# Attention ahead of the spatial branch, and the attention's bias read from two rows of SBUF

## The chip, the cores and the metric

The kernel runs on the 8 cores of one Trainium2 chip. Each core computes 128 of the 1024 tokens and all of them run the same program on their own inputs; no core waits for another. The metric is the device time of the slowest core, in microseconds (us); lower is better. A core has five engines, each with its own instruction queue: PE (TensorE, matrix products into PSUM), ACT (ScalarE), DVE (VectorE), POOL (GpSimd) and SP (SyncE, which here only issues DMAs). An engine takes its instructions strictly in order, so an instruction that waits for a semaphore holds up all that stand behind it on that engine.

## The reference

One layer of a streaming encoder. One projection of the normalised input feeds three branches; their outputs, each times SiLU of its gate, are concatenated, projected back and added to x.

```python
h = _rmsnorm(x, norm_g[l])
proj = jnp.einsum('bsd,de->bse', h, w_in[l])                 # 2048 -> 5120
ua, va, ga, q, k, v, gb, xc, gc = jnp.split(proj, pts, axis=-1)
ya = _spatial_gating(ua, va, a_ln_g[l], a_ln_b[l], a_w_s[l], a_b_s[l])
yb = _swa_sink_attention(q, k, v, b_sinks[l], rel_bias)
yc = _multiscale_pool(xc, c_w_pool[l], c_scale[l])
mix = jnp.concatenate([ya * jax.nn.silu(ga), yb * jax.nn.silu(gb), yc * jax.nn.silu(gc)], axis=-1)
x = x + jnp.einsum('bse,ed->bsd', mix, w_out[l])
return _rmsnorm(x, final_g)
```

The spatial branch applies gelu to u and v, a layer norm to v, and mixes v over blocks of 128 tokens. The attention has 16 heads of 64 over windows of 128 keys, a sink logit for each head, and a bias that depends on the distance of key and query alone:

```python
buckets = _t5_buckets(kj - (WIN_CHUNKS - 1) * CHUNK - qi)
bias = jnp.transpose(rel_bias.astype(jnp.float32)[buckets], (2, 0, 1))
logits = logits + bias.reshape(B_KV_HEADS, B_GQA, CHUNK, BAND)[None, None]
```

The pooling branch takes trailing means of xc over 2, 4, 8 and 16 tokens, less the token, and maps each channel group. All data are 32-bit floats.

## The kernel before

**Steps.** The weights come in 56 steps of 1 MB: 40 for the projection (ten groups of 512 columns, four steps each, one for each 512 rows) and 16 for the output projection (four groups of 512 columns, four chunks of rows each). STEPS is written out by hand: the projection groups in the order of PROJECTIONS, then the output groups o0, o1 and o2 chunk by chunk of the mixed rows, then o3. MIX_QUARTERS is the order of those chunks. A name with a group, such as last_step("q0"), is the number of the group's last step.

**How a step runs.** SP loads step n into one of six buffers w_raw (load_w); from step 6 on it waits until the low half of step n - 6 is made. ACT copies the data to w_hi, rounded to the format of TensorE (split_hi); DVE makes the rest, w_lo = w_raw - w_hi (split_lo); there are four buffers of each. PE multiplies: high by high, high by low and low by high, twelve products of 128x512 in a step of a token group (token_step). ACT and DVE split three steps ahead of PE (AHEAD). Steps 0 to 15 and the last five come in two pieces, the first and the very last in four.

**What stands between the steps.** Every engine runs the same loop over the steps and, at the numbers written down in tables (SCORES_AT, AT_SWAP, AT_GELU, AT_SGU, AT_SILU, AT_MIX, AT_POOL_MAP, AT_MIX_TURN), does the work of the branches. PE does the work of number n after step n, ACT and DVE do theirs of number J ahead of splitting step J + 3. For each of the four pieces of the attention, of four heads each: scores (PE), softmax_scores (DVE, bias added here, one to two steps later), exponentials (ACT), turn_probs (PE), copy_probs (ACT), values (PE); attended_out (DVE) closes two pieces at a time. turn_mix (PE), mix_high (ACT) and mix_low (DVE) turn one chunk of the gated branches into the operand of the output steps.

**The bias.** bias_table (PE, behind step 0) multiplies the bucket table by a one-hot matrix and gets, for each of 192 distances, the bias of the 16 heads; copy_table (ACT) puts it into table_sb, 96 partitions by 2 by 16. POOL writes it by two small DMAs to rel_table in DRAM. SP, behind the load of step AT_BIAS, waits for that and reads it back in two DMAs, one for each half of the heads: 64 partitions, each a window of 4 KB that starts 32 bytes after the one before, so that the windows overlap. POOL then makes a masked copy of the bias, for which the first softmax waits.

**POOL's queue**, in order: constants, the two DMAs of the table, sum_squares (the sum over channels for the first norm), the sinks of pieces 0 and 1, pool_rows_of_x (the pooling of xc), the mask of the spatial weights, the bias, the layer norm of va, the scale of the pooling map, the sinks of pieces 2 and 3, the DMA of final_g, and the products of the attention with its gates.

## Time and profile before

| | |
|---|---|
| median of the runs shown | 218.49 us (2 runs, 212.24 and 224.73) |
| the profiled execution | 212.24 us |
| its span on the slowest core (core 4), first to last instruction | 210.5 us |
| busy share of that span: PE, DVE, ACT, POOL | 91%, 82%, 72%, 31% |
| moved by DMA | 63.43 MB, a mean of 301 GB/s |

The profile is that of one execution on its slowest core. Busy means that an instruction ran; matrix products are pipelined, so a busy PE is not PE at its peak. The trace gives for every instruction its start, its length and, where the engine stood idle ahead of it, what ended the idle time. A load's landing is seen where ACT, which had waited for it, starts to copy it. The DMA share is the mean busy share of the core's 16 DMA engines.

### The profile page before, as it was taken

The numbers are of one execution on the slowest core, as the hardware profiler recorded it, in microseconds if no ns is written. First come the engines' busy times: TensorE is split into PE (matmuls) and PEld (weight loads), VectorE is DVE, ScalarE is ACT, GpSimd is POOL, SyncE is SP. The second block draws the span as 40 slices with busy tenths as digits, with TensorE's granted clock in tenths as the row PEclk, the third lists the DMA queues.
The fourth block names the chain that finished last, engine by engine and source line by source line (L and its number), as shares of the span: only waits on it lengthen the run. The fifth ranks groups of instructions, "written<-read, shape, count | busy, mean of one in ns | idle before, by whom it ended". The sixth has DMA issues, their size and how long they took to land.

```text
span 210.5 us, 2737 instructions; the slowest of 8 cores (207.2 to 210.5 us)
## 1 busy us (share of the span) xinstructions
PE 191.5 (91%) x1026; PEld 159.6 (76%) x1026; DVE 173.6 (82%) x147; ACT 150.6 (72%) x181; POOL 64.5 (31%) x45
## 2 busy tenths in 40 slices
PE   7779999957999999988899979998999999999970
PEld 7779999945888888655678757776777888888850
DVE  1568776999999999548797999976899959999952
ACT  5559875867687684466769998839959497866732
POOL 1040300892059993069910010010400320420420
PEclk9789999996999999999999999999999999999995
DMA  5999999999999999999999999999999999996005
GB/s 107 283 322 349 327 316 322 339 311 305 339 335 345 338 323 334 262 381 316 335 322 353 344 321 312 328 352 324 357 325 352 341 333 315 332 314 228 15 0 199
DMA packets 13711, 63.43 MB, mean 301 GB/s; under 512 B 1745, under 2 KB 2049, under 8 KB 9217
## 3 DMA queue, kind: packets, MB, share of 16 engines
q1 hardware_dynamic: 13408, 63.18, 91.5%
q8 instruction: 8, 0.13, 0.2%
q10 hardware_dynamic: 194, 0.05, 0.1%
q14 instruction: 5, 0.04, 0.1%
q0 software_dynamic: 96, 0.02, 0.1%
HBM read 62.19 MB, written 1.06 MB: 301 GB/s over the span
## 4 chain that ended last, share of the span: by engine, by line
DMA 35%; PE 27%; DVE 23%; ACT 7%; issue 3%; SPq 2%; ACTq 0%; DVEq 0%
DMA w_raw<-w_dram 35%; DVE w_lo L611 19%; PE quad L816 7%; PE quad L817 7%; PE quad L821 7%; ACT w_hi L417 5%; SPq L265 1%; PE rest L816 1%; PE rest L817 1%; PE rest L821 1%; PE rest L980 1%; DVE kv_t L632 1%; ACT logits L461 1%; ACT L461 1%; PE quad L939 1%
## 5 line engine op out<-in xcount | busy, mean ns | idle before, releaser
L611 DVE TENSOR_TENSOR w_lo<-w_raw,w_hi 128x1024 fp32r<-128x1024 f32 (+2 forms) x81 | 144.3, 1820 | 25.0 <-ACT w_hi L417 24.8
L417 ACT ACTIVATE w_hi<-w_raw 128x1024 fp32r<-128x1024 f32 (+2 forms) x81 | 110.7, 1384 | 38.6 <-DMA w_raw<-w_dram 36.5
L816 PE MATMUL rest<-w_hi,x_split 128*128 128x512 f32 x128 | 52.4, 410 | 4.5 <-DVE kv_t L627 3.9
L817 PE MATMUL rest<-w_hi,x_split 128*128 128x512 f32 x128 | 50.7, 396 | 0.0
L821 PE MATMUL rest<-w_lo,x_split 128*128 128x512 f32 x128 | 36.6, 398 | 2.3 <-DVE w_lo L611 2.3
L816 PEld LDWEIGHTS rest<-w_hi,x_split 128*128 128x128 f32 x128 | 24.4, 190 | 10.3 <-DVE kv_t L627 4.1
L821 PEld LDWEIGHTS rest<-w_lo,x_split 128*128 128x128 f32 x128 | 24.0, 191 | 9.2 <-DVE w_lo L611 4.3
L817 PEld LDWEIGHTS rest<-w_hi,x_split 128*128 128x128 f32 x128 | 24.5, 191 | 4.7
L816 PE MATMUL quad<-w_hi,mix_hi 128*128 128x512 f32 x64 | 25.4, 397 | 0.0
L817 PE MATMUL quad<-w_hi,mix_lo 128*128 128x512 f32 x64 | 25.0, 390 | 0.0
L821 PE MATMUL quad<-w_lo,mix_hi 128*128 128x512 f32 x64 | 18.3, 390 | 0.0
L798 PE MATMUL rest<-x_split,w_hi 128*128 128x384 f32 x64 | 14.4, 365 | 2.7 <-ACT w_hi L417 2.7
L821 PEld LDWEIGHTS quad<-w_lo,mix_hi 128*128 128x128 f32 x64 | 12.0, 188 | 2.6
L816 PEld LDWEIGHTS quad<-w_hi,mix_hi 128*128 128x128 f32 x64 | 12.0, 188 | 2.5
L798 PEld LDWEIGHTS rest<-x_split,w_hi 128*128 128x128 f32 x64 | 11.6, 203 | 3.1 <-issue 3.1
L817 PEld LDWEIGHTS quad<-w_hi,mix_lo 128*128 128x128 f32 x64 | 12.0, 188 | 2.4
L390 POOL TENSOR_TENSOR mix_b<-mix_b,attended 128x512 f32<-128x512 f32 x2 | 5.5, 2744 | 25.5 <-DVE attended L661 14.9
L315 POOL TENSOR_TENSOR x_square<-x_square 128x768 f32<-128x768 f32 x3 | 7.3, 2418 | 13.9 <-issue 13.7
L798 PE MATMUL quad<-x_split,w_hi 128*128 128x288 f32 x64 | 10.3, 303 | 0.0
L603 DVE SCALAR_TENSOR_TENSOR x_split<-x_raw,consts_sb,x_split 128x192 fp32r<-128x192 f32 x16 | 5.9, 414 | 5.0 <-ACT x_split L407 5.0
L805 PEld LDWEIGHTS rest<-x_split,w_lo 128*128 128x128 f32 x64 | 9.2, 203 | 0.3 <-DVE w_lo L611 0.2
L805 PE MATMUL rest<-x_split,w_lo 128*128 128x192 f32 x64 | 9.1, 282 | 0.0
(128 smaller groups left out, 190.1 us busy)
## 6 DMA issues: line engine op xcount, KB each, us to landing
w_raw<-w_dram SPq DMA_DIRECT2D x35, 1024.0 KB, 13.9
w_raw<-w_dram SPq DMA_DIRECT2D x38, 512.0 KB, 14.8
w_raw<-w_dram SPq DMA_DIRECT2D x8, 256.0 KB, 9.2
x_raw<-x_t_dram SPq DMA_DIRECT2D x3, 384.0 KB, 10.2
out_dram<-y SPq DMA_DIRECT2D x4, 256.0 KB, 2.5
x_own_sb<-x_own_dram SPq DMA_DIRECT2D x1, 768.0 KB, 12.9
maps_sb<-maps_dram SPq DMA_DIRECT2D x1, 512.0 KB, 11.9
bias<-rel_table SPq DMA_DIRECT2D x2, 256.0 KB, 13.8
```

The lines of the kernel that those rows point to most:

```text
L265: sp.dma_start(w_raw[n % RAW_SLOTS][:, at], piece).then_inc(w_loaded[n % RAW_SLOTS][part], 16)
L315: settle(pool.tensor_tensor(x_square[:, 0:4, :], x_square[:, 0:4, :], x_square[:, 4 * c:4 * c + 4, :], ALU.add))
L390: pool.tensor_tensor(mix[i][:], mix[i][:], attended[:, half, :], ALU.mult).then_inc(mixed[i], 1)
L417: sc.activation(w_hi[n % SPLIT_SLOTS][:, at], w_raw[n % RAW_SLOTS][:, at], ACT.Copy).then_inc(hi_done, 1)
L461: sc.activation(part, part, ACT.Exp, bias=minus_max[:, m, b:b + 1], accum_out=row_sum[:, m, b:b + 1]).then_inc(exp_done, 1)
L603: ve.scalar_tensor_tensor(out=x_split[:, k, 1, :], in0=x_raw[:, k, :], scalar=norm_g_sb[:, k:k + 1], in1=x_split[:, k, 0, :].bitcast(F32), ...
L611: ve.tensor_tensor(w_lo[n % SPLIT_SLOTS][:, at], w_raw[n % RAW_SLOTS][:, at], w_hi[n % SPLIT_SLOTS][:, at].bitcast(F32), ALU.subtract).the ...
L798: pe.matmul(banks[:, t, 0:2 * span], w_hi[n % SPLIT_SLOTS][:, at], x_split[:, kt, :, first_token:SPAN], start=kt == 0, stop=False)
L805: mm = pe.matmul(banks[:, t, 0:span], w_lo[n % SPLIT_SLOTS][:, at], x_split[:, kt, 0, first_token:SPAN], start=False, stop=kt == KT - 1)
L816: pe.matmul(bank, high(kt), hi, start=kt == 0 and not begun, stop=False)
L817: pe.matmul(bank, low(kt), hi, start=False, stop=False)
L821: mm = pe.matmul(bank, high(kt), w_lo[n % SPLIT_SLOTS][:, G * k:G * k + G], start=False, stop=kt == KT - 1)
```

## The change

Three things are changed.

1. The order of the projection groups. q0 and q1 come right behind kv and xc, so the attention begins at step 15 instead of 23; va and ua follow, then gb0 and gb1, then ga and gc. In the output steps the two attention chunks (b0, b1) come first, then a, then c. The tables of step numbers follow. Since the PSUM banks are used in another order, va, ua and gb0 are now copied out of PSUM first (evict) and gelu and SiLU are applied to them in SBUF later; ga, gc and gb1 get their SiLU straight from PSUM.
2. The path of the bias. The table in DRAM is gone. SP, behind the load of step 7, gathers table_sb by four DMAs into two rows of SBUF, table_row, 6 KB in partition 0 and 6 KB in partition 64. Behind the load of step 11 it waits for them and reads the 64 overlapping windows of each half out of that one partition, SBUF to SBUF, into the same places as before.
3. POOL's queue. The bias now stands ahead of pool_rows_of_x; the sinks of pieces 2 and 3, the scale of the map and the DMA of final_g stand ahead of the layer norm.

The diff, cut to its core:

```diff
-PROJECTIONS = ("kv", "xc", "va", "ua", "q0", "q1", "ga", "gc", "gb0", "gb1")
-MIX_QUARTERS = ("a", "c", "b0", "b1")
+PROJECTIONS = ("kv", "xc", "q0", "q1", "va", "ua", "gb0", "gb1", "ga", "gc")
+MIX_QUARTERS = ("b0", "b1", "a", "c")
...
-AT_GELU = (last_step("va") + 1, last_step("ua") + 1)
-AT_LN = AT_GELU[1] + 1
-AT_SGU = AT_LN + 9
-SCORES_AT = (23, 26, 29, 32)
+SCORES_AT = (15, 18, 21, 24)
...
-AT_MIX_TURN = (38, 39, 42, 45)
-AT_MAPS, AT_BIAS, AT_OWN = 20, 22, 36
+AT_GELU = SCORES_AT[3] + TO_EXP + 1
+AT_LN = AT_GELU + 2
+AT_SWAP = (25, 30)
+AT_SGU = 36
+AT_SILU = (AT_LN + 1, AT_LN + 2, last_step("ga") + 1, last_step("gc") + 1)
+AT_MIX = (AT_SILU[2] + 2, AT_SILU[3] + 1)
+AT_POOL_MAP = 39
+AT_MIX_TURN = (36, 37, 39, 42)
+AT_BIAS, AT_MAPS, AT_OWN = 11, 22, 36
...
+        table_row = place("table_row", [P, REL * HEADS // 2], offset=at_logits)
...
                 load_w(n)
+                if n == AT_BIAS - 4:
+                    sp.wait_ge(table_copied, 1)
+                    for t in range(2):
+                        for i in range(2):
+                            half = slice(REL // 2 * HEADS // 2 * i, REL // 2 * HEADS // 2 * (i + 1))
+                            sp.dma_start(table_row[CHUNK * t:CHUNK * t + 1, half].rearrange("p (x m) -> p x m", x=REL // 2),
+                                         table_sb[:, i, HEADS // 2 * t:HEADS // 2 * t + HEADS // 2]).then_inc(table_stored, 16)
...
                 if n == AT_BIAS:
-                    sp.wait_ge(table_stored, 16 * 2)
+                    sp.wait_ge(table_stored, 16 * 4)
                     for t in range(2):
-                        sp.dma_start(bias[CHUNK * t:CHUNK * t + CHUNK, 1, :, :].rearrange("p s m -> p (s m)"),
-                                     bass.AP(table.tensor, REL * (HEADS // 2) * t, [[HEADS // 2, CHUNK], [1, P * HEADS // 2]])
+                        row = table_row[CHUNK * t:CHUNK * t + 1, :]
+                        windows = bass.AP(row.tensor, CHUNK * t * REL * (HEADS // 2),
+                                          [[REL * (HEADS // 2), 1], [HEADS // 2, CHUNK], [1, P * HEADS // 2]])
+                        sp.dma_start(bias[CHUNK * t:CHUNK * t + CHUNK, 1, :, :].rearrange("p s m -> p (s m)"), windows
                                      ).then_inc(bias_loaded, 16)
...
-            pool.wait_ge(table_copied, 1)
-            for t in range(2):
-                pool.dma_start(table[t].rearrange("(i x) m -> x i m", i=2),
-                               table_sb[:, :, HEADS // 2 * t:HEADS // 2 * t + HEADS // 2]).then_inc(table_stored, 16)
...
             sum_squares()
-
             pool.wait_ge(consts_loaded, 16)
+            pool.wait_ge(bias_loaded, 16 * 2)
             for m in range(2):
                 set_sinks(m)
...
-            def gelu(name, tile, done):
+            def gelu(i, tile, done):
+                sc.wait_ge(early_copied, i + 1)
+                sc.activation(tile[:], tile[:], ACT.Gelu).then_inc(done, 1)
...
-                if i not in MIX_B:
-                    sc.wait_ge(early_copied, i + 1)
+                if name == "gb0":
+                    sc.wait_ge(early_copied, 3)
                     sc.activation(mix[i][:], mix[i][:], ACT.Silu).then_inc(gated[i], 1)
                 else:
+                    sc.wait_ge(map_scaled, 1)
                     sc.wait_ge(step_done, last_step(name) + 1)
...
             def pool_map():
                 pe.wait_ge(map_scaled, 1)
-                pe.wait_ge(attended_done, 1)
+                pe.wait_ge(mix_lo_done, 2)
```

How the change moves instructions, at three places. In these rows w_raw_50 to w_raw_55 are the six load buffers (step n goes into number 50 + n mod 6).

SP's queue before, loads of steps 20 to 23; the bias (two DMAs out of DRAM) stands behind the load of step 22:

```order
L265 DMA w_raw_52<-w_dram 128x2048
L285 DMA maps_sb<-maps_dram 128x1024
L265 DMA w_raw_53<-w_dram 128x2048
L265 DMA w_raw_54<-w_dram 128x2048
L289 DMA bias<-rel_table 64x1024 x2
L265 DMA w_raw_55<-w_dram 128x2048
```

SP's queue now, loads of steps 7 to 12 (two DMAs each):

```order
L265 DMA w_raw_51<-w_dram 128x1024 x2
L289 DMA table_row<-table_sb 1x96x8 x4
L265 DMA w_raw_52<-w_dram 128x1024 x2
L265 DMA w_raw_53<-w_dram 128x1024 x2
L265 DMA w_raw_54<-w_dram 128x1024 x2
L265 DMA w_raw_55<-w_dram 128x1024 x2
L299 DMA bias<-table_row 64x1x1024 x2
L265 DMA w_raw_50<-w_dram 128x1024 x2
```

The bias has moved eleven loads forward, and the four DMAs of the gather stand four loads ahead of it.

POOL's queue before, from the end of the pooling of xc (xc_t) to the layer norm of va, with the semaphores that each instruction waits for:

```order
L331 TENSOR_TENSOR xc_t<-pool_b,xc_t 128x2x128 [waits pool_settled]
L361 MEMSET maps_sb 64x4x64 [waits late_loaded,pool_settled]
L365 TENSOR_SCALAR bias<-bias,consts_sb 128x512 [waits bias_loaded,consts_set]
L366 COPY bias<-bias 128x512
L370 TENSOR_SCALAR va<-va,rstd_ln,shift_ln 128x512 [waits ln_inv,bias_ready]
```

POOL's queue now, from the end of the sum of squares (x_square) to the beginning of the pooling:

```order
L326 TENSOR_TENSOR x_square<-x_square 128x192 [waits pool_settled]
L343 COPY logits_67<-consts_sb 128x4 [waits bias_loaded,consts_loaded]
L343 COPY logits_68<-consts_sb 128x4
L364 TENSOR_SCALAR bias<-bias,consts_sb 128x512 [waits sink_set]
L365 COPY bias<-bias 128x512
L332 TENSOR_TENSOR xc_t<-xc_t,rstd_row 128x576 [waits rstd_done,xc_summed,bias_ready]
L336 TENSOR_TENSOR pool_a<-xc_t 128x4x143 [waits pool_settled]
```

The two bias operations have moved from behind the pooling to ahead of it, and the wait for the bias with them.

PE's queue before, around the last turn of a chunk of the mix (mix_b_81), between output steps 45 and 46 (w_lo_61 belongs to step 45, w_hi_58 to step 46):

```order
L821 MATMUL quad<-w_lo_61,mix_hi 128x512 [waits lo_done]
L821 MATMUL quad<-w_lo_61,mix_hi 128x512 x3
L980 MATMUL rest<-ident,mix_b_81 128x128 [waits mix_lo_done,mixed_b1]
L980 MATMUL rest<-ident,mix_b_81 128x128 x3
L816 MATMUL quad<-w_hi_58,mix_hi 128x512 [waits hi_done,mix_lo_done]
```

PE's queue now, around the last turn (mix_c), between output steps 42 and 43:

```order
L826 MATMUL quad<-w_lo_62,mix_hi 128x512 [waits lo_done]
L826 MATMUL quad<-w_lo_62,mix_hi 128x512 x3
L985 MATMUL rest<-ident,mix_c 128x128 [waits mix_lo_done,mixed_c]
L985 MATMUL rest<-ident,mix_c 128x128 x3
L821 MATMUL quad<-w_hi_59,mix_hi 128x512 [waits hi_done,mix_lo_done]
```

The last chunk is now the one of the pooling branch, and its turn stands three steps earlier.

## Rows read from the trace of the kernel before

**Rows 1.** the page, the span in 40 equal slices of 5.26 us

```profile
PEclk9789999996999999999999999999999999999995
DMA  5999999999999999999999999999999999996005
GB/s 107 283 322 349 327 316 322 339 311 305 339 335 345 338 323 334 262 381 316 335 322 353 344 321 312 328 352 324 357 325 352 341 333 315 332 314 228 15 0 199
```

**Rows 2.** waits: engine, line, waited for: us in total, times, longest

```profile
ACT w_hi L417 <- DMA w_raw<-w_dram: 36.5, 43, 3.7
```

**Rows 3.** busy time by stretch; behind the comma PEclk, DMA share, GB/s

```profile
84.89:93.32 8.43, 7.31 (x33) 5.22 (x32) 4.59 (x2) 4.41 (x4) 2.08 (x1) 1.00 1.00 319
93.32:127.58 34.26, 31.58 (x158) 23.77 (x157) 28.97 (x20) 27.93 (x35) 13.54 (x8) 1.00 1.00 333
196.80:205.00 8.20, 7.06 (x32) 5.51 (x30) 5.93 (x9) 3.48 (x10) 3.87 (x3) 1.00 0.00 0
206.50:208.50 2.00, 0.00 (x0) 0.00 (x0) 0.00 (x0) 0.10 (x1) 0.00 (x0) 0.50 0.95 354
```

**Rows 4.** timeline of PE, its last product: start, length, instruction

```profile
203.47 0.39 PE L821 MATMUL quad<-w_lo,mix_hi 128*128 128x512 f32 x1
```

**Rows 5.** timeline of ACT, high halves (steps 11, 21, 23, 34)

```profile
50.75 1.06 ACT L417 ACTIVATE w_hi<-w_raw 128x1024 fp32r<-128x1024 f32 x1 [0.42 <-DMA w_raw<-w_dram]
...
84.89 1.92 ACT L417 ACTIVATE w_hi<-w_raw 128x2048 fp32r<-128x2048 f32 x1 [3.53 <-DMA w_raw<-w_dram]
...
93.32 1.91 ACT L417 ACTIVATE w_hi<-w_raw 128x2048 fp32r<-128x2048 f32 x1 [2.07 <-DMA w_raw<-w_dram]
...
127.58 1.92 ACT L417 ACTIVATE w_hi<-w_raw 128x2048 fp32r<-128x2048 f32 x1 [0.90 <-DMA w_raw<-w_dram]
```

**Rows 6.** timeline of PE, first products of steps 11 and 12

```profile
59.13 0.39 PE L816 MATMUL rest<-w_hi,x_split 128*128 128x512 f32 x1
...
61.85 0.39 PE L816 MATMUL rest<-w_hi,x_split 128*128 128x512 f32 x1
```

**Rows 7.** timeline of DVE, one low half

```profile
138.54 2.28 DVE L611 TENSOR_TENSOR w_lo<-w_raw,w_hi 128x2048 fp32r<-128x2048 f32 x1
```

**Rows 8.** DMA issues: count, KB each, median us to landing

```profile
w_raw<-w_dram SPq DMA_DIRECT2D x35, 1024.0 KB, 13.9
...
consts_sb<-consts_dram ACTq DMA_DIRECT2D x1, 14.5 KB, 3.1
```

**Rows 9.** timeline of POOL

```profile
22.00 1.63 POOL L350 DMA_DIRECT2D rel_table<-table_sb  x2 [6.67 <-ACT table_sb L435]
...
60.08 2.20 POOL L323 TENSOR_TENSOR xc_t<-xc_t,rstd_row 128x576 f32<-128x576 f32 x1 [11.58 <-DVE rstd_row L620]
...
77.57 2.67 POOL L331 TENSOR_TENSOR xc_t<-pool_b,xc_t 128x256 f32<-128x256 f32 x1
...
91.24 3.22 POOL L365 TENSOR_SCALAR bias<-bias,consts_sb 128x512 f32<-128x512 f32 x1 [9.92 <-DMA bias<-rel_table]
...
95.13 2.90 POOL L370 TENSOR_SCALAR va<-va,rstd_ln,shift_ln 128x512 f32<-128x512 f32 x1
...
101.41 1.29 POOL L372 TENSOR_TENSOR va<-va,rows_sb 128x512 f32<-128x512 f32 x1
```

**Rows 10.** groups of POOL's instructions: count, busy us, mean ns, idle before

```profile
L390 POOL TENSOR_TENSOR mix_b<-mix_b,attended 128x512 f32<-128x512 f32 x2 | 5.5, 2744 | 25.5 <-DVE attended L661 14.9 <-ACT mix_b L499 10.5
```

**Rows 11.** the chain that ended last, in order of time: start, length

```profile
149.91 0.62 PE quad L939 x16
150.52 0.58 PE quad L925 x4
...
160.78 0.62 PE quad L939 x16
```

**Rows 12.** timeline of ACT, high halves of the last step's four pieces

```profile
195.82 2.18 ACT L417 ACTIVATE w_hi<-w_raw 128x512 fp32r<-128x512 f32 x4
```

**Rows 13.** timeline of DVE, low halves of the last step's four pieces

```profile
197.58 4.24 DVE L611 TENSOR_TENSOR w_lo<-w_raw,w_hi 128x512 fp32r<-128x512 f32 x4
```

More of the change, by code:

```diff
@@ L156, in build @@
         at_mix = top[0]
-        mix = {name: place(f"mix_{name}", [P, G]) for name in ("a", "c", "b0", "b1")}
+        mix = {name: place(f"mix_{name}", [P, G]) for name in ("a", "c", "b1", "b0")}
         mix = [mix[name] for name in MIX_QUARTERS]
@@ L358, in _ @@
             pool.wait_ge(sink_set, 2)
+            pool.tensor_scalar(bias[:, 0, CHUNK:P, :], bias[:, 1, CHUNK:P, :], mask_sb, None, ALU.add).then_inc(bias_ready, 1)
+            pool.tensor_copy(bias[:, 0, 0:CHUNK, :], bias[:, 1, 0:CHUNK, :]).then_inc(bias_ready, 1)
+            pool.wait_ge(bias_ready, 2)
             pool_rows_of_x()
+            for m in range(2, PIECES):
+                pool.wait_ge(exp_done, 4 * (m - 1))
+                set_sinks(m)
+            pool.wait_ge(sink_set, PIECES)
             pool.wait_ge(late_loaded, 16)
@@ L558, in _ @@
                         exponentials(m)
-                for name, tile in (("ga", mix[MIX_A]), ("gc", mix[MIX_C])):
+                for name, tile in (("va", va), ("ua", ua), ("gb0", mix[MIX_B[0]])):
                     if J == last_step(name) + 1:
                         evict(name, tile)
-                if J == AT_GELU[0]:
-                    gelu("va", va, va_done)
-                if J == AT_GELU[1]:
-                    gelu("ua", ua, ua_done)
+                if J == AT_GELU:
+                    gelu(0, va, va_done)
+                if J == AT_GELU + 1:
+                    gelu(1, ua, ua_done)
                 if J == AT_LN:
@@ L1034, in weight_steps @@
                "xc": span(4096, G), "gb0": four(3072, 0), "gb1": four(3072, 4), "ga": span(1024, G), "gc": span(4608, G)}
-    mixed_rows = (span(0, G), span(1536, G), four(512, 0), four(512, 4))
+    mixed_rows = (four(512, 0), four(512, 4), span(0, G), span(1536, G))
     steps = []
```

69 lines of the change are left out of this document (27 added, 42 removed).

## The prediction

> **What bounds the kernel now.** I read the slices of the page first. The DMA row stands at 9 from the second slice to the thirty-sixth, at 305 to 381 GB/s but for two slices of 262 and 283, and falls to nothing only in slices 38 and 39 [rows 1]. So the core's DMA engines are busy from the first weights to the last, and what they carry is the weight steps, 1 MB each. The waits say the same from the other side: ScalarE, which makes the high half of each step, waited 36.5 us in 43 pieces for weights to land, the largest sum of any engine's waits [rows 2]. Next comes what lies between the last landing and the end. The DMA share is 0.00 from 196.8 us on [rows 3], and TensorE ends its last product at 203.47 + 0.39 = 203.9 us [rows 4]. TensorE therefore trails the loads by 7.1 us at the end. From there to the end of the span (210.5) are 6.6 us of root, scaling and stores, and the execution took 212.24 us, 1.7 more than the span. So the time is: end of loading 196.8, plus lag 7.1, plus tail 6.6, plus 1.7 outside the span.
>
> Two paces matter. Weight steps landed 3.11 us apart: the high halves of steps 23 and 34 start as their data land, at 93.32 and 127.58, eleven steps in 34.26 us [rows 5]. TensorE alone needs 2.72 us for a step: step 11 begins at 59.13 and step 12 at 61.85 [rows 6]. So TensorE gains 0.39 us a step on the loads wherever nothing else stops it, and a load that takes longer is never made good, since the loads have no slack of their own.
>
> **The change part by part.** *The bias load.* It stays on SyncE's queue, two DMAs of 64 rows of 4 KB. Only its source moves, from DRAM to one partition (0 for the first half, 64 for the second), and its place, from behind load 22 to behind load 11. What it costs today is read from the landings around it. Step 21 lands at 84.89 and step 23 at 93.32 [rows 5]; two steps and both halves of the bias took 8.43 us, two steps alone take 6.22, so the bias holds the queue for 2.2 us. That goes.
>
> What comes in its place the trace does not show: no DMA reads one partition from many engines at once. From below, the nearest row is the store of the output, which also reads SBUF: 354 GB/s over 16 engines at a share of 0.95 [rows 3]. 512 KB at that rate are 1.5 us. From above, take one engine of that store. 354 / (16 x 0.95) is 23.3 GB/s, and each of its rows of 2 KB comes out of one partition, so 23.3 GB/s out of one partition are shown. If the partition gives no more than that to all 16 engines together, each half takes 262,144 B / 23.3 GB/s = 11.25 us, and both 22.5 us, one after the other, since they stand in the same queue. I take 22.5. The rows that read a partition through another door are far slower still: ScalarE takes 1.92 us for 8 KB of each partition, which is 4.3 GB/s [rows 5], and VectorE 2.28 us for two inputs of 8 KB, 7.2 GB/s [rows 7]. A price of 1.5 us would need a partition that yields 354 GB/s, fifteen times the best rate that any row here has out of one. The store reaches that sum by reading 128 partitions. Nothing excludes a worse price, with 16 engines disturbing each other on one row; twice 22.5 is my outer end.
>
> The Trainium skill, "SBUF — State Buffer", section "Door 1: The DMA port swizzle", states that DMA bandwidth follows the number of SBUF ports that the partitions reach, and that partitions 0 to 3 lie on one port and were measured at 27.6 GB/s. By an estimate from that page each half would take 9.5 us and both 19.0; the time would then be 3.5 us below my sum. No run here shows it yet.
>
> *The gather.* Four DMAs of 96 pieces of 32 bytes replace two small ones that GpSimd issued. They go behind load 7. From below they cost nothing, being 12 KB in all. From above, a small load on a nearly empty queue, consts_sb, landed 3.1 us after its issue [rows 8]. In a full queue that latency lies beside other packets, so I take 0.5 us. SyncE waits for the gather ahead of the bias, behind load 11. Queued behind that wait are load 12 and all later ones. A load lands 13.9 us after its issue [rows 8], some four steps deep, so a few us of late issue leave the engines fed. Nothing for this wait. If that cover were gone it would cost what is left of the gather's landing, up to 3.1 us.
>
> *GpSimd.* Two DMA issues at 22.00 (1.63 us) go; GpSimd has nothing to do then, so nothing is gained. The two bias operations (91.24 to 95.13) now stand ahead of the pooling of x (60.08 to 80.24), and GpSimd waits for the bias ahead of both [rows 9]. Queued behind that wait is the pooling, about 20 us, and behind that the sinks of pieces 2 and 3. With load 11 landing at about 50.8 [rows 5], the bias lands at 50.8 + 0.5 + 22.5 = 73.8, the bias is ready at about 78 and the pooling done at about 98. The first softmax stands on VectorE behind the low half of step 18. Step 12 lands at 73.8 + 3.1 = 76.9, and step 18 six paces later, at 95.6: 17 us to spare. Piece 2 needs its sink after step 24 (114): 16 us to spare. Both are covered; without cover each would be paid in full, since VectorE's low halves stand behind the softmax and free the slots for loads.
>
> *The new order of stages.* The 40 projection and 16 output steps keep their weights, bytes and products. ScalarE gets one copy more, gelu now works from SBUF, and its waits for loads cover that. The mixing of the first two chunks now hangs on GpSimd: normalising va takes 7.5 us (95.13 to 102.7) [rows 9] and each gate product 2.7 [rows 10], in all 12.9 us between step 31's statistics and step 37's turn, against six paces of 3.11. That is tight but fits with a lag as today. What is gained is at the end. Of the attention, two value products (0.62 us each) and one turn of probabilities (0.58) stand behind step 36 now [rows 11] and move ahead of it, while the spatial product (about 0.6) comes behind it: 1.2 us less TensorE work after step 36. The last turn of mix stands behind step 42 instead of 45: three more steps in which TensorE gains 0.39 us, 1.2 us. So the lag at the end falls from 7.1 to 4.7. It can't fall below what the last quarter of a step needs: 2.18 / 4 for its high half [rows 12], 4.24 / 4 for its low half [rows 13], and three products, 2.3 us in all. It may also stay at 7.1.
>
> *Sum.* Loading ends at 196.8 - 2.2 + 22.5 + 0.5 = 217.6. Lag 4.7, tail 6.6, outside 1.7: 230.6 us, against the 212.24 of the profiled execution (8.7% more). The runs shown were 212.24 and 224.73, median 218.49; the sum is made against the first, and stands 5.5% above that median.
>
> **The rivals.**
>
> *The partition serves all 16 engines (not slower).* If a partition's row is read as fast as any, the bias costs 1.5 us. Loading ends at 196.8 - 2.2 + 1.5 + 0.5 = 196.6, and the time is 209.6 us, 1.2% less than before. For it speaks that the bias row is read in pieces of 4 KB, contiguous, and that nothing in the trace shows a partition saturated. Against it speak the rates per partition above. It decides from a price of 8.4 us, 62 GB/s out of one partition: below that the time stays under 216.5, within 2%. With the lag at its floor of 2.3 it would be 207.2, just faster by over 2%.
> The Trainium skill, "DMA: Bandwidth & Descriptors", section "Where 436 GB/s comes from", says that the fabric binds an SBUF to SBUF transfer, at 435 GB/s. By that rule the bias would cost an estimated 1.2 us, and this rival would win by 0.3 us more. The store's 354 GB/s agree with the rule for 128 partitions; of one partition no row here speaks.
>
> *The halves overlap.* They read different partitions. If engines that finish early with the first half pull the second beside it, both take 11.25 us, and the time is 219.3 us, 3.3% more. Against it: all 16 engines carry four rows of each half in the same order.
>
> *The engines disturb each other.* At twice the price, 253 us.
>
> *A new wait on GpSimd* takes the place of the old ones: the turn behind step 36 comes 2 to 3 us late. TensorE would win that back in the 19 steps behind it (19 x 0.39 = 7.4), so it moves the lag within 2.3 to 7.1 and has no case of its own.
>
> **How the numbers follow.** The forecast has 0.68, with its own range from 222 (bias 17 us, lag 2.3) to 234 (bias 22.5, lag 7.1, a gather of 1.5). The rival without a price has 0.22, between 207 and 212. The overlap has 0.06, the disturbance 0.04. To hold eight in ten the range must reach the second case: 209 to 234, which leaves out its fast end, the disturbance and tails of the forecast. Two per cent (4.2 us) is about what a measurement of this kernel can tell from no change. Faster by more needs no price and the lag at its floor: 0.06. Within: the rest of that rival and some overlap, 0.17. Slower: 0.77.
>
> **What would show it.** In the changed profile each half of the bias should hold the queue for about 11 us: slices of 25 GB/s or little more between about 51 and 74 us, with the DMA row still at 9. TensorE should stand still from the end of step 11, near 62, to about 75. The granted clock fell to 6 tenths after the wait ahead of step 8, in slice 10 [rows 1], and should fall there again. From step 12 on the paces should be as before, and loading end near 217. The forecast is wrong if the slices there stay above 100 GB/s. It is also wrong in its second term if TensorE ends more than 8 or less than 2 us after the last load.

## The result, and the profile after

The changed kernel takes 214.37 us (median), against 212.57 us for the kernel before in runs on the same chip: a ratio of 1.0076, 95% interval [1.0057, 1.0094]. (The medians are over all runs; the ratio leaves out those in which one half of the cores showed a lower granted clock than the other.) It is slower by 0.8%: within the 2% that I had called no change, though the interval stays above 1, and far from the 8.7% that I had forecast.

The profiled execution of the changed kernel took 214.37 us, with a span of 212.6 on its slowest core (core 2). Its slices, 5.3 us each (PEclk, DMA share, GB/s):

```profile
PEclk9999999999979999999999999999999999999995
DMA  6999999999999999999999999999999999996005
GB/s 119 278 328 318 323 344 345 283 317 201 285 387 291 323 339 334 324 348 342 338 341 331 336 342 337 337 338 345 299 319 347 316 333 321 351 335 231 14 0 197
```

As in [rows 1], the DMA row stands at 9 to the thirty-sixth slice. What I had looked for, slices of 25 GB/s from 51 to 74 us, is not there. Slices 10 and 11 (47.8 to 58.5 us) fall to 201 and 285, and slice 12 rises to 387. The clock dips to 7 tenths in that same slice 12, for one slice, as it had dipped to 6 in slice 10 of [rows 1].

Stretches of core 2 (columns as in [rows 3]): ahead of the bias, in it, behind it, twenty microseconds later, and at the end.

```profile
43.00:48.00 5.00, 5.00 (x36) 4.65 (x35) 5.00 (x5) 3.32 (x5) 0.00 (x0) 1.00 1.00 325
48.00:56.00 8.00, 8.00 (x39) 6.68 (x38) 5.02 (x7) 3.20 (x6) 0.00 (x0) 1.00 0.99 214
56.00:62.00 6.00, 3.21 (x13) 1.92 (x12) 1.92 (x2) 2.58 (x3) 2.47 (x4) 0.92 1.01 375
66.00:84.00 18.00, 16.63 (x82) 12.36 (x81) 17.01 (x10) 11.53 (x12) 17.22 (x11) 1.00 0.99 328
...
199.77:207.50 7.73, 5.89 (x26) 4.53 (x25) 5.93 (x10) 3.64 (x11) 4.41 (x3) 1.00 0.00 0
```

From 48 to 56 us the DMA engines are busy (0.99) and move 214 GB/s, two thirds of the 328 of the fourth row; then they move 375 for a while. By the forecast they would have shown some 25.

SyncE's issues of the gather and the bias (start, length of the issuing, count), and their size and median time to landing:

```profile
21.31 3.99 SPq L289 DMA_DIRECT2D table_row<-table_sb  x4
...
38.17 1.31 SPq L299 DMA_DIRECT2D bias<-table_row  x2
```

```profile
bias<-table_row SPq DMA_DIRECT2D x2, 256.0 KB, 16.9
...
table_row<-table_sb SPq DMA_DIRECT2D x4, 3.0 KB, 13.8
```

ScalarE around the bias, the high halves of the two pieces of step 11 and of the first of step 12:

```profile
49.28 1.06 ACT L422 ACTIVATE w_hi<-w_raw 128x1024 fp32r<-128x1024 f32 x1 [0.66 <-DMA w_raw<-w_dram]
50.68 1.06 ACT L422 ACTIVATE w_hi<-w_raw 128x1024 fp32r<-128x1024 f32 x1 [0.35 <-DMA w_raw<-w_dram]
58.99 1.06 ACT L422 ACTIVATE w_hi<-w_raw 128x1024 fp32r<-128x1024 f32 x1 [6.79 <-DMA w_raw<-w_dram]
60.26 1.06 ACT L422 ACTIVATE w_hi<-w_raw 128x1024 fp32r<-128x1024 f32 x1 [0.21 <-DMA w_raw<-w_dram]
```

So ScalarE waits 6.8 us for step 12. TensorE feels 2.4 us of that, at step 12's first product, and ends at 205.27 + 0.39 = 205.66, 5.9 us behind the last landing (199.77, from which the DMA share is 0.00):

```profile
60.10 0.50 PE L821 MATMUL rest<-w_hi,x_split 128*128 128x512 f32 x1 [2.42 <-ACT w_hi L422]
...
205.27 0.39 PE L826 MATMUL quad<-w_lo,mix_hi 128*128 128x512 f32 x1
```

GpSimd, whose sinks wait for the bias and whose pooling stands behind it:

```profile
58.10 0.32 POOL L343 COPY logits<-consts_sb 128x4 f32<-128x4 f32 x2 [20.59 <-DMA bias<-table_row]
58.53 1.58 POOL L364 TENSOR_SCALAR bias<-bias,consts_sb 128x512 f32<-128x512 f32 x1
...
82.00 2.67 POOL L340 TENSOR_TENSOR xc_t<-pool_b,xc_t 128x256 f32<-128x256 f32 x1
```

The second half of the bias landed at 57.96. The pooling ends at 84.7 (82.00 + 2.67), 13 us earlier than I had worked out.

### The profile page after: what moved, and what is told of

Same layout as the page of the kernel before. It is cut to its first block, busy times and chain, and to the rows that moved or that the text cites. A ratio compares the mean times of both kernels' runs of the same rounds, so it can differ in the third digit from the quotient of the medians.

```text
span 212.6 us, 2743 instructions; the slowest of 8 cores (208.4 to 212.6 us)
## 1 busy us (share of the span) xinstructions
PE 192.4 (90%) x1026; PEld 157.9 (74%) x1026; DVE 173.6 (82%) x147; ACT 151.7 (71%) x182; POOL 59.2 (28%) x43
## 4 chain that ended last, share of the span: by engine, by line
DMA 43%; DVE 30%; ACT 15%; issue 6%; SPq 4%; ACTq 0%; DVEq 0%
DMA w_raw<-w_dram 43%; DVE w_lo L616 26%; ACT w_hi L422 8%; SPq L265 3%; ACT logits L466 1%; DVE y L717 1%; DVE kv_t L637 1%; SPq L259 1%; ACT rest L521 1%; ACT L500 1%; ACT L485 1%; ACT L466 1%; DVE logits L646 1%; DVE rstd_row L625 1%; ACT probs_t L474 0%
## 5 line engine op out<-in xcount | busy, mean ns | idle before, releaser
L822 PE MATMUL rest<-w_hi,x_split 128*128 128x512 f32 x128 | 50.6, 395 | 0.0
L826 PE MATMUL rest<-w_lo,x_split 128*128 128x512 f32 x128 | 37.2, 403 | 2.5 <-DVE w_lo L616 2.5
L826 PEld LDWEIGHTS rest<-w_lo,x_split 128*128 128x128 f32 x128 | 23.5, 191 | 11.0 <-DVE w_lo L616 6.6
L803 PE MATMUL rest<-x_split,w_hi 128*128 128x384 f32 x64 | 13.6, 349 | 2.9 <-ACT w_hi L422 2.9
L404 POOL TENSOR_TENSOR y<-y,final_g_sb 128x512 f32<-128x512 f32 x3 | 5.1, 1710 | 38.5 <-ACT rest L521 38.5
L803 PEld LDWEIGHTS rest<-x_split,w_hi 128*128 128x128 f32 x64 | 11.1, 194 | 3.5 <-issue 3.5
L608 DVE SCALAR_TENSOR_TENSOR x_split<-x_raw,consts_sb,x_split 128x192 fp32r<-128x192 f32 x16 | 7.9, 533 | 4.8 <-ACT x_split L412 4.8
L343 POOL COPY logits<-consts_sb 128x4 f32<-128x4 f32 x4 | 1.1, 282 | 36.8 <-DMA bias<-table_row 20.6
L324 POOL TENSOR_TENSOR x_square<-x_square 128x768 f32<-128x768 f32 x3 | 8.1, 2690 | 11.0 <-issue 10.9
L810 PE MATMUL quad<-x_split,w_lo 128*128 128x144 f32 x64 | 8.3, 273 | 1.1 <-DVE w_lo L616 1.1
```

The costliest lines, as they stand in the source:

```text
L324: settle(pool.tensor_tensor(x_square[:, 0:4, :], x_square[:, 0:4, :], x_square[:, 4 * c:4 * c + 4, :], ALU.add))
L404: pool.tensor_tensor(y[:, c, :], y[:, c, :], final_g_sb[:, c, :], ALU.mult).then_inc(y_weighed, 1)
L608: ve.scalar_tensor_tensor(out=x_split[:, k, 1, :], in0=x_raw[:, k, :], scalar=norm_g_sb[:, k:k + 1], in1=x_split[:, k, 0, :].bitcast(F32), ...
L803: pe.matmul(banks[:, t, 0:2 * span], w_hi[n % SPLIT_SLOTS][:, at], x_split[:, kt, :, first_token:SPAN], start=kt == 0, stop=False)
L810: mm = pe.matmul(banks[:, t, 0:span], w_lo[n % SPLIT_SLOTS][:, at], x_split[:, kt, 0, first_token:SPAN], start=False, stop=kt == KT - 1)
L822: pe.matmul(bank, low(kt), hi, start=False, stop=False)
```

## The experiments

For each kernel I took, on all eight cores of its profiled execution, the landing of each step's last piece. The table has the medians over the cores, in us: when step 11 lands, how far behind it step 12 lands, the time from step 12's landing to step 23's, the last landing, and the lag from there to TensorE's last product. The ratios are against the kernel before on the same chip: it took 212.6 us where the first two rows come from, 212.0 for the next four and 218.2 for the last four.

| kernel | step 11 lands | step 12 behind it | steps 12 to 23 | last landing | lag | ratio of times |
|---|---|---|---|---|---|---|
| before | 49.8 | 3.5 | 38.8 | 195.5 | 7.1 | 1 |
| changed | 50.6 | 9.3 | 36.1 | 196.8 | 5.5 | 1.0076 [1.0057, 1.0094] |
| new order, bias through DRAM | 51.1 | 5.1 | 36.3 | 194.4 | 5.5 | 0.9993 [0.9966, 1.0019] |
| old order, bias from SBUF | 49.8 | 3.5 | 42.6 | 196.8 | 7.7 | 1.0127 [1.0088, 1.0166] |
| queue emptied ahead of the bias | 49.4 | 22.1 | 37.0 | 211.2 | 5.4 | 1.0760 [1.0725, 1.0794] |
| halves three steps apart | 50.4 | 5.3 | 37.4 | 194.9 | 5.4 | 0.9955 [0.9932, 0.9978] |
| *another chip:* changed | 50.6 | 9.1 | 36.1 | 198.5 | 12.8 | 1.0130 [1.0042, 1.0217] |
| bias loaded twice | 50.4 | 25.9 | 36.2 | 214.8 | 12.9 | 1.0916 [1.0829, 1.1003] |
| eight rows instead of two | 52.6 | 4.8 | 36.5 | 196.6 | 12.4 | 1.0122 [1.0037, 1.0206] |
| halves three steps apart | 50.2 | 5.3 | 37.3 | 195.9 | 12.1 | 0.9966 [0.9919, 1.0014] |

The chip of the first four runs below granted every kernel a lower clock (the kernel before took 222.4 us on it), so of these only transfers and landings are used. On the chip of the last four rows TensorE was granted about 0.9 of its clock and trails the loads by 12 to 13 us; their ratios are compared among themselves.

Step 12 lands 9.3 us behind step 11 in the changed kernel, where a plain pace is 3.1: the bias cost the queue 6.2 us. Two theories stood at the start. **A:** a partition that 16 engines read at once is a slow source, and the 6 us went there. **B:** the source is as good as any, as my first rival had it, and the time went to the gather, to the wait for it or to the new order. When the transfers below came out three times as long as 6 us, A became **A1:** the engines carry older loads beside the bias, and its cost is what is left when these run out.

**The transfers by themselves.** Behind the last store, one load of w into src and then single transfers, each waited for before the next, the whole set twice.

```diff
+            test(src[:], w[0].rearrange("(p d) -> p d", p=P))
...
+                test(dst["d_own"][0:64, :], src[0:64, 0:1024])
...
+                test(dst["d_one"][0:64, :], windows_of(0, 64))
...
+                test(dst["d_two"][0:64, :], windows_of(0, 64))
+                test(dst["d_two"][64:128, :], windows_of(64, 64))
```

> The changed kernel, and behind its last store a row of transfers by themselves, each waited for, all done twice (first a load of 1 MB into the source). 256 KB of 64 rows of 4 KB go from 64 partitions each with its own row, from 64 overlapping windows of one partition, and from four partitions (neighbours 0 to 3, or 0, 4, 8, 12); twice that from partitions 0 and 64 together, or from partition 0 alone; 16, 4 and 1 windows of one partition; and the same windows out of DRAM. Theory A, a partition that 16 engines read at once is a slow source: in the changed kernel about 6 us of the load queue went to the two halves, so 64 windows of one partition should take 3 us or more beyond the latency of a small transfer (about 2 us), against 1 us beyond it for 64 partitions; if the limit is the partition's own, four neighbours take as long as four partitions further apart; if it is shared by neighbours, only the four further apart are faster. Theory B, the source is as good as any and the time went to the gather, to the wait for it or to the new order: all transfers of 256 KB take the same, about 2.5 to 3 us.

SyncE's issues in the first pass (start, length of the issuing): 64 rows from 64 partitions; 128 from 128; 64 windows of one partition; the two halves from partitions 0 and 64; both from partition 0; 64 windows from the four neighbours 0 to 3; from partitions 0, 4, 8 and 12; smaller sets of windows; and windows out of DRAM.

```profile
228.40 0.51 SPq L322 DMA_DIRECT2D d_own<-src  x1
231.29 0.50 SPq L322 DMA_DIRECT2D d<-src  x1
234.19 0.50 SPq L322 DMA_DIRECT2D d_one<-src  x1
245.32 1.13 SPq L322 DMA_DIRECT2D d_two<-src  x2
264.03 1.10 SPq L322 DMA_DIRECT2D d_same<-src  x2
284.78 3.00 SPq L322 DMA_DIRECT2D d_port<-src  x4
295.96 2.82 SPq L322 DMA_DIRECT2D d_ports<-src  x4
302.19 6.65 SPq L322 DMA_DIRECT2D d_win<-src  x3
309.99 4.69 SPq L322 DMA_DIRECT2D d_dram<-w_dram  x3
```

The stretches between those issues (last two columns: DMA share, GB/s):

```profile
228.40:231.30 2.90, 0.00 (x0) 0.00 (x0) 0.00 (x0) 0.00 (x0) 0.00 (x0) 0.50 0.43 90
...
234.20:245.30 11.10, 0.00 (x0) 0.00 (x0) 0.00 (x0) 0.00 (x0) 0.00 (x0) 0.50 0.77 24
245.30:264.00 18.70, 0.00 (x0) 0.00 (x0) 0.00 (x0) 0.00 (x0) 0.00 (x0) 0.50 0.78 28
...
284.80:296.00 11.20, 0.00 (x0) 0.00 (x0) 0.00 (x0) 0.00 (x0) 0.00 (x0) 0.50 0.76 23
296.00:302.20 6.20, 0.00 (x0) 0.00 (x0) 0.00 (x0) 0.00 (x0) 0.00 (x0) 0.50 0.58 42
310.00:313.50 3.50, 0.00 (x0) 0.00 (x0) 0.00 (x0) 0.00 (x0) 0.00 (x0) 0.50 0.28 75
```

One half takes 11.1 us from one partition, 2.9 from 64 and 3.5 out of DRAM. The two halves take 18.7 us though their partitions differ, both from one partition 20.8. The second pass agrees within 0.1 us. Four neighbouring partitions are no faster than one (11.2), four that lie four apart are (6.2). So the limit is real, it is near what I had assumed (11.25 a half), and it is one that neighbours share. The Trainium skill, "SBUF — State Buffer", section "Door 1: The DMA port swizzle", puts partitions 0 to 3 on one port of about 27 GB/s and 0, 4, 8 and 12 on four; the runs agree, with 24 GB/s out of one partition, 23 out of four neighbours and 42 out of four that lie four apart, the time of issue and landing included. The estimate that the prediction drew from that page, 19.0 us for two halves one after the other, lies 0.3 from the measured 18.7. Theory B falls here, as it had 2.5 to 3 us for every transfer of 256 KB.

**The two halves of the change, first chip.** The new order with the old path of the bias, and the old order with the new path. Both edits are shown against the changed kernel and cut. The second kernel is the kernel before in all but the path of the bias (gather behind load 18, bias behind load 22) and the first sinks, which GpSimd sets behind the bias.

```diff
-                    sp.wait_ge(table_stored, 16 * 4)
+                    sp.wait_ge(table_stored, 16 * 2)
...
-                        sp.dma_start(bias[CHUNK * t:CHUNK * t + CHUNK, 1, :, :].rearrange("p s m -> p (s m)"), windows
+                        sp.dma_start(bias[CHUNK * t:CHUNK * t + CHUNK, 1, :, :].rearrange("p s m -> p (s m)"),
+                                     bass.AP(table.tensor, REL * (HEADS // 2) * t, [[HEADS // 2, CHUNK], [1, P * HEADS // 2]])
```

> The changed kernel with the bias going through DRAM as before (stored by GpSimd, read back behind load 11); the new order and GpSimd's new order stay. Theory A: the 4 us that the rows of SBUF cost more than DRAM come back, the loads end about 4 us earlier, the time is 1 to 2% less than the changed kernel's and about 0.99 of the kernel before. Theory B: no difference to the changed kernel, 1.008 of the kernel before.

```diff
-PROJECTIONS = ("kv", "xc", "q0", "q1", "va", "ua", "gb0", "gb1", "ga", "gc")
+PROJECTIONS = ("kv", "xc", "va", "ua", "q0", "q1", "ga", "gc", "gb0", "gb1")
...
-AT_BIAS, AT_MAPS, AT_OWN = 11, 22, 36
+AT_MAPS, AT_BIAS, AT_OWN = 20, 22, 36
```

> The kernel before with the bias read from two rows of SBUF (gather behind load 18, bias behind load 22, as before); GpSimd sets the sinks of pieces 0 and 1 behind the bias. Theory A: loads end about 4 us later and the time is 1.015 to 1.02 of the kernel before. Theory B: 1.00.

They took 222.2 and 225.1 us where the kernel before took 222.4. Both were run again, below, on a chip that granted 0.96 to 1.00 of the clock.

**The bias loaded twice,** the second time into the place that GpSimd's masked copy overwrites.

```diff
+                        for copy in (0, 1):
+                            sp.dma_start(bias[CHUNK * t:CHUNK * t + CHUNK, copy, :, :].rearrange("p s m -> p (s m)"), windows
+                                         ).then_inc(bias_loaded, 16)
```

> The changed kernel with each half of the bias read twice from its row (the second copy goes to the half of the bias that GpSimd overwrites, so the result is the same). Theory A: the second reading costs what the first did, 6 us of the load queue, and the time rises by 5 to 6 us, to about 1.03 of the kernel before. Theory B: 512 KB at the usual rate, 1.6 us, 1.015 of the kernel before.

This missed: 243.7 us against 222.4, where 1.03 was expected, and in its profile step 12 landed 27.7 us behind step 11 (core 5). It was run again with a new expectation, below.

**The new order alone,** with the bias through DRAM.

> Again the changed kernel with the bias through DRAM. Measured by themselves the two halves out of two partitions took 18.7 us, out of DRAM 4.65; in the changed kernel they took 6.5 us of the load queue (step 12 landed 9.6 us behind step 11 instead of 3.1). Theory A (a slow source, hidden in part): the last load lands about 5 us earlier than in the changed kernel, and the time is 0.98 to 0.99 of the kernel before. Theory B (the source costs nothing, the order does): 1.008 of the kernel before.

0.9993, where 0.98 to 0.99 was expected: no gain, and the interval leaves room for 0.34% at most. Against the changed kernel the last landing is 2.4 us earlier, not 5. Against the kernel before the loads end 1.1 us earlier and the lag is 1.6 shorter; on the slowest core TensorE ends 1.4 us earlier (202.5 against 203.9). That is a single execution of each, and the timed runs leave room for 0.7 us of it at most. Step 12 lands 5.1 us behind step 11 here too, where a plain pace is 3.1: out of DRAM the bias costs about 2 us.

**The queue emptied ahead of the bias.** SyncE waits for the two pieces of step 11 to land before it issues the bias, so that no older load is left beside it.

```diff
                     sp.wait_ge(table_stored, 16 * 4)
+                    for part in range(2):
+                        sp.wait_ge(w_loaded[n % RAW_SLOTS][part], 16 * piece_loads(n, part))
                     for t in range(2):
```

> The changed kernel, but SyncE also waits until both parts of load 11 have landed before it issues the bias, so that no older load is left in the queue; loads 12 and later stand behind the bias as before. Two theories of why 18.7 us by itself cost only 6.5 in the queue. Theory A1 (older loads hide it): the 16 engines carry their shares of the queue independently; engines that come to the bias early wait at the partition while others still carry older loads. Without older loads all 16 meet at the partition, and step 12 lands about 20 to 23 us behind step 11: the time rises by 14 us or more, to 1.07 of the kernel before. Theory A2 (younger loads pass it): an engine goes on with loads 12 and later while its pieces of the bias wait; then the younger loads hide it as well as before, step 12 lands 9 to 12 us behind step 11 (2 to 3 of them an empty queue), and the time is 1.01 to 1.03.

1.076, 227.9 us: this comes close to the 230.6 that I had forecast. The slices (5.7 us each), two stretches of core 4, SyncE's issue of the bias and ScalarE's wait for step 12:

```profile
PEclk9999999999855999999999999999997999999998
...
GB/s 131 287 333 321 336 341 325 306 145 26 41 95 317 329 333 344 331 337 354 340 344 340 349 334 340 328 326 326 315 346 343 315 338 325 343 329 279 17 0 185
```

```profile
50.00:60.00 10.00, 7.38 (x33) 5.79 (x31) 2.50 (x5) 0.73 (x3) 0.00 (x0) 1.00 0.95 34
60.00:68.00 8.00, 0.00 (x0) 0.00 (x0) 0.00 (x0) 0.00 (x0) 0.00 (x0) 0.54 0.79 79
```

```profile
49.27 1.17 SPq L301 DMA_DIRECT2D bias<-table_row  x2
...
69.54 1.06 ACT L424 ACTIVATE w_hi<-w_raw 128x1024 fp32r<-128x1024 f32 x1 [18.81 <-DMA w_raw<-w_dram]
```

Here are the slices of 26 and 41 GB/s, TensorE with no instruction from 60 to 68 us and the fall of the clock that the prediction described. On this core the halves were issued at 49.3 and 49.9 and landed at 60.4 and 68.3, that is 11.1 and 19.0 us after the first issue, which are the durations of the transfers by themselves. A2, which had younger loads hide the bias as well and step 12 land 9 to 12 us behind step 11, fails with 22.1. The DMA share stays at 0.95 and 0.79, so that row alone does not tell a stalled transfer from a useful one; GB/s beside it does.

**The halves three steps apart,** the first behind load 11, the second behind load 14. Nothing else is changed.

```diff
-                if n == AT_BIAS:
-                    sp.wait_ge(table_stored, 16 * 4)
-                    for t in range(2):
+                for t in range(2):
+                    if n == AT_BIAS + 3 * t:
+                        sp.wait_ge(table_stored, 16 * 4)
```

> The changed kernel with the second half of the bias issued behind load 14 instead of behind load 11, right after the first. By theory A1 each half (9.3 us by itself) has older loads of its own to hide behind, and the two together cost 2 to 4 us of the load queue instead of 6.5: the last load lands 2 to 4 us earlier than in the changed kernel, and the time is 0.99 to 1.00 of the kernel before. By a fixed price for each byte (3.2 us for a half wherever it stands) it stays at 1.008.

0.9955 [0.9932, 0.9978]: a little faster than the kernel before, where a fixed price for each byte would have left it at 1.008. The bytes, the partitions and the number of DMAs are those of the changed kernel; only the loads that stand beside each half differ, and with them when the second half is there. SyncE's two issues, and ScalarE's wait for step 12, 2.5 us where it was 6.8:

```profile
37.65 0.72 SPq L299 DMA_DIRECT2D bias<-table_row  x1
...
49.18 2.67 SPq L299 DMA_DIRECT2D bias<-table_row  x1
...
54.46 1.06 ACT L422 ACTIVATE w_hi<-w_raw 128x1024 fp32r<-128x1024 f32 x1 [2.50 <-DMA w_raw<-w_dram]
```

Between steps 11 and 12 stands the first half alone. The second shows in the next column: steps 12 to 23 take 37.4 us where they take 36.1 in the changed kernel. So both halves cost 2.2 + 1.3 = 3.5 us, against 6.2 together and 2.0 out of DRAM, and the last landing is 1.9 us earlier than in the changed kernel.

**The old order with the bias from SBUF.**

> Again the old order with the bias out of two rows of SBUF. Theory A: step 23 lands about 10 us behind step 22 instead of 4.6, the last load 3 to 4 us later than in the kernel before, and the time is 1.015 to 1.02 of it. If only the new order costs time: 1.00.

1.0127. Steps 12 to 23, among which the bias stands in this order, take 42.6 us against 38.8 before, 3.8 more. With the 2.2 that the bias took there through DRAM this makes 6.0 us, the 6.2 of the changed kernel again, at another place of the program. The last landing is only 1.3 us later than before, where 3 to 4 were expected.

**Eight rows instead of two.** Each half of the table is gathered into four partitions, four apart, and each serves 16 windows.

```diff
+                        for k in range(4):
+                            for i in range(2):
...
+                                at = CHUNK * t + 4 * k
+                                sp.dma_start(table_row[at:at + 1, half].rearrange("p (x m) -> p x m", x=REL // 2),
```

The edit is cut; the gathers of the second half of the heads, eight of the 16, stand behind load 8.

> The changed kernel with the table gathered into four partitions for each half (0, 4, 8, 12 and 64, 68, 72, 76; 16 small DMAs instead of 4) and 16 windows read from each, all behind load 11 as in the change. Measured by themselves 64 windows took 11.1 us from one partition as from four neighbours, and 6.2 us from four partitions that lie 4 apart. If the sharing of one partition, or of a group of neighbours, is what costs, step 12 lands 5 to 6 us behind step 11 instead of 9.3, as with the bias out of DRAM, and the time is 0.995 to 1.00 of the kernel before. If reading SBUF in many windows costs as such, it stays at 9.3 and 1.008; if the small DMAs of the gather cost, it gets worse by their number.

This missed: 1.0122, no different from the changed kernel beside it (1.0130). Step 12 does land sooner behind step 11 (4.8 us against 9.1), but step 11 itself lands 2.0 us later, and 16 gathers stand in the queue ahead of it instead of four. SyncE's issues in this kernel and, below, in the changed one on the same chip:

```profile
20.94 7.96 SPq L291 DMA_DIRECT2D table_row<-table_sb  x8
...
30.18 6.86 SPq L291 DMA_DIRECT2D table_row<-table_sb  x8
```

```profile
20.77 3.73 SPq L289 DMA_DIRECT2D table_row<-table_sb  x4
```

Issuing them holds SyncE for 14.8 us instead of 3.7. The last landing is 1.9 us earlier in the profiled executions and the time is the same, with an interval of 0.8% to either side. So it stays open whether eight rows would gain where TensorE keeps its full clock.

**The bias loaded twice, third chip.**

> Again the changed kernel with each half of the bias read twice. By theory A1 the older loads have already hidden what they can: the second 18.7 us are paid in full, step 12 lands 27 to 28 us behind step 11, and the time is 1.09 to 1.10 of the kernel before. By a price for each byte step 12 lands 15 to 16 us behind step 11, and the time is 1.035 to 1.04.

1.0916 [1.0829, 1.1003], 17 us over the changed kernel beside it. Were the price proportional to the bytes, a second 512 KB would have cost another 6 us. The page's slices (5.9 us each) and ScalarE's wait for step 12:

```profile
GB/s 135 299 350 332 351 339 303 302 64 59 100 114 246 337 313 334 335 339 343 349 341 335 342 337 321 353 351 339 346 284 307 309 321 295 307 325 122 0 0 178
```

```profile
75.91 1.06 ACT L423 ACTIVATE w_hi<-w_raw 128x1024 fp32r<-128x1024 f32 x1 [25.21 <-DMA w_raw<-w_dram]
```

Step 12 lands 16.8 us later than in the changed kernel beside it. So the second copy is paid nearly in full (18.7 by itself): whatever the older loads cover, they cover it once. The edit puts the two copies of the first half one behind the other and then those of the second, so 512 KB come out of one partition before the other is read; by themselves two such copies took 20.8 us.

**The changed kernel and the halves apart, third chip,** for the comparison.

> The changed kernel itself, beside the others on the same chip: 1.008 of the kernel before.

> Again the halves behind loads 11 and 14, beside the changed kernel on the same chip: 0.995 of the kernel before and 0.988 of the changed kernel.

1.0130 [1.0042, 1.0217] and 0.9966 [0.9919, 1.0014]: the halves apart take 1.6% less than the changed kernel beside them (217.4 us against 220.9), and whether they are faster than the kernel before stays open on this chip.

## Why the prediction was wrong

**The step that failed** is "both 22.5, one after the other, since they stand in the same queue", taken as what the bias adds to the end of loading. As a duration the term was near: 22.5 forecast, 18.7 measured by itself, 19.0 from issue to landing in an empty queue. As a cost in the queue it was 9.3 - 3.1 = 6.2 us. I added the transfer's duration to the end of loading as if all 16 engines had nothing else to carry. But the bias was issued at 38.2, with loads in front of it that landed until 50.7. The rows after show what happened to them: no slice at 25 GB/s, but 214 GB/s at a full DMA share for eight microseconds, so weights move beside the bias, and then 375.

The traces also tell when the single shares of a DMA end. Each of these DMAs raises its semaphore sixteen times by one, and I take each of these marks as the end of one engine's share. First and last mark, medians over the cores, in us:

| kernel | load 11, last piece | bias | load 12, first piece |
|---|---|---|---|
| changed | 46.3, 50.6 | 47.6, 57.4 | 50.1, 58.4 |
| queue emptied ahead of the bias | 46.0, 49.4 | 59.3, 68.0 | 61.2, 69.3 |
| halves three steps apart (first half) | 46.2, 50.4 | 47.2, 52.8 | 48.7, 53.9 |

In the changed kernel the engines come to the bias one after another, over 4.3 us. The first are through with both halves and with a piece of load 12 at 50.1 (if an engine takes its shares in the order of issue), before the last have brought load 11: an engine need not wait for the others. The Trainium skill, "DMA: Bandwidth & Descriptors", section "Queues, rings and completion order", has each of a queue's engines work through a ring of its own and says that completion is not first in, first out for an issuing engine; the marks agree (50.1 for load 12 against 50.6 for load 11). From the first engine's arrival (46.3) to the bias's last mark are 11 us, not the 18.7 of the transfer by itself. So A1 is half of the account. Some 4 of these 11 us lie beside the end of load 11, and the other 7 are about what the queue lost; by these marks the rest of the 18.7 is not hidden but never spent. (An engine that reads its first rows of the bias ahead of its mark for load 11 would make the 11 a little longer.) In the emptied queue all engines come together, sixteen of the bias's 32 marks lie between 59.3 and 60.6, and the transfer takes its whole duration.

Why the transfer is shorter when the engines come apart is not shown. Two halves read at the same time out of their two partitions would fit, since the first engines are in load 12 before half of the bias's marks have come (52.0); but the first half alone, in the kernel with the halves apart, also takes less than by itself (6.6 us from the first engine's arrival, against 11.1 from its issue). What the runs show is the condition: without older loads ahead of it the transfer costs its whole duration (22.1 us between the landings, a pace of 3.1 included, 1.076), with twice the transfer the second is paid nearly in full (25.9, 1.092), and with loads on both sides of each half both cost 3.5 us instead of 6.2 (0.9955).

In the prediction I had used the depth of the queue [rows 8], but only to argue that SyncE's late issue costs nothing. The same row should have been used a second time: loads four steps deep stand beside the transfer.

The other terms, point by point:

*The old bias load.* 2.2 us were taken off. Steps 12 to 23 take 2.7 us less (38.8 to 36.1). Right within half a microsecond.

*The gather.* 0.5 forecast. Twelve gathers more went with 2.0 us in the landing of step 11, 0.17 each; by an estimate from that, four cost 0.7. The landings themselves don't resolve it: step 11 lands at 50.6 with four gathers ahead of it and at 51.1 with none (the new order with the bias through DRAM).

*The waits.* SyncE's wait for the gather cost nothing that the landings show, since loads 8 to 11 had been issued. GpSimd's covers held with more room than worked out, because the bias came at 58 and not at 73.8.

*End of loading.* 196.8 + 20.8 = 217.6 was forecast and 199.77 is in the profile, 3.0 more than before. Step 12 is 6.0 late against before (60.2 to 54.2), step 23, behind which the bias stood before, 3.7 (97.0 to 93.3). Over the cores step 23 is 3.9 late by the table (96.0 to 92.1) and the last landing 1.3. So "never made good" does not hold to the microsecond; the old order with the bias from SBUF shows the same (3.8 and 1.3).

*The lag.* Forecast 4.7, measured 5.9 in the profile and 5.5 over the cores, from 7.1: two thirds of the forecast gain (1.6 instead of 2.4). The lag goes with the order, 5.4 to 5.5 in the four kernels of the upper rows that have the new one, 7.1 and 7.7 in the two that have the old; which of its moves makes it, the turn of mix or the work of the attention, no run separates. And with the old path of the bias the new order gains nothing that the timed runs show. So this term is supported by the traces alone.

*Tail and outside.* 6.6 and 1.7 forecast; 212.6 - 205.66 = 6.9, and 214.37 - 212.6 = 1.8. The sum with the measured terms is 199.8 + 5.9 + 6.9 + 1.8 = 214.4.

*The rivals.* The first, a partition that serves all engines, gave 209.6, nearer to 214.4 than my forecast, for a reason that the transfers by themselves refute: 28 GB/s and not 354. The fabric's rate, which I set beside it, does not hold for a source in one partition either. The overlap of the halves gave 219.3 and lies as near, 4.9 off. By themselves the halves overlap little (18.7 against twice 11.1), but in the full queue both together took the 11 us that this rival gave them (11.25), and engines that finish early were its condition; I had set against it that all engines carry the halves in the same order, which does not make them come at the same time. What it lacked is that a part of these 11 us lies beside older loads. That cover was in none of my cases. (The lower end of the forecast's own range, a bias of 17 us and a lag of 2.3, adds up to 222.7 and not 222; nothing hangs on it.)

**What stays open.** Why the new order's earlier end in the traces does not show in the timed runs. Why the loads make up 2.5 us behind step 23. Why the transfer is shorter when the engines come to it apart. How much the cover is worth for other depths of the queue: the runs have it with the loads of four steps in front, and with none.

## What to carry to other kernels

A slow DMA in a deep queue can cost less than its duration: price it by itself, then ask how many older loads are still under way beside it. Here these spread the engines' arrival over 4.3 us, and 18.7 us became 6.2; a second such transfer right behind was paid nearly in full. If it must be slow, cut it and put the pieces some loads apart; here that alone took 1.6% off on the chip that ran both (220.9 to 217.4 us), and 1.2% by the ratios of the others (1.0076 to 0.9955). And look for rows four partitions apart before many engines are fed from one partition or from neighbours (6.2 us against 11.1 by themselves); but count the DMAs that prepare them, which here left nothing of the gain.

## What the runs showed of the hardware that was not expected

Sixty-four windows of 4 KB out of one partition took 11.1 us, out of DRAM 3.5, in the transfers by themselves: for these overlapping windows the way out of DRAM is three times as fast as the one out of one partition. Two halves from partitions that lie 64 apart, issued one right behind the other, took 18.7 us and not the 11.1 of one, though four partitions four apart, in four DMAs, did share the work (6.2). The DMA share stays at 0.79 and more in the stall of the emptied queue, at 34 and 79 GB/s: busy engines are no sign that bytes move. And the engines of one queue drift apart: between the first and the last mark of a piece of 512 KB lie 4.3 us at load 11 and, behind the bias, 8.3 at load 12.
